# The opening of a streaming encoder: three row tiles first, three of the low parts on VectorE, the tables later, and a first piece that takes the high parts first

### What is the reference?

```
xn = rms_norm(x, norm_attn_g)            # 1,088 rows
h  = xn @ w_in                           # 1024 x 2816: q, k, v of the mixers A, C, D, B
o  = concat[A(h), B(h), C(h), D(h)]      # four kinds of attention; B, C, D add bias tables
x  = x + o @ w_out
x  = x + swiglu(rms_norm(x, norm_ffn_g)) # hidden width 2816
y  = rms_norm(x, final_norm_g)
```

### What was edited?

At the beginning every queue and engine handles tiles 0 to 2 first. The gain comes in on ScalarE's queue; slabs 0 and 1 are loaded right behind tile 2, and the tables behind tile 5. Slab 0 is cast to its high part on ScalarE. The low parts of halves 3, 4 and 5 (of tiles 1 and 2) are subtracted on VectorE, the others stay on GpSimd. Fill 0 stands right behind the transposes of tile 2 and does eight high x high matmuls, then eight with the low part of the slab, then eight with the low part of x, and waits for each operand when it comes to it. The strips follow fills 2, 3 and 4, and have a place of their own in memory, so that a copy no longer waits for their store.

```
-            load_x(0)   gain_attn   load_x(1)   load_x(2)
-            tables, select           load_win(0)   load_win(1)   load_x(3..8)
-            gain_ffn, sinks, subln, lam_in           load_win(2)
+            load_x(0)   load_x(1)   load_x(2)   load_win(0)   load_win(1)   load_x(3..5)
+            tables, select           load_x(6..8)   load_win(2)
+            gain_ffn, sinks, subln, lam_in           # (these two blocks in short form)
...
+                    if n == 0:
+                        pe.wait_ge(xhi_ready, 6)
+                        pe.wait_ge(win_hi_ready, 1)
...
+                    if n == 0:
+                        for d in steps:
+                            pe.matmul(bank(b, width), win_hi[:, slot, d], xhi[:, d, at:at + width], start=d == 0, stop=False)
+                        pe.wait_ge(win_split, 1)
+                        for d in steps:
+                            pe.matmul(bank(b, width), win_lo[:, slot, d], xhi[:, d, at:at + width], start=False, stop=False)
+                        pe.wait_ge(xlo_ready, low_count(5))
+                        pe.wait_ge(xlo_dve_ready, len(LO_ON_DVE))
+                        for d in steps:
+                            mm = pe.matmul(bank(b, width), win_hi[:, slot, d], xlo[:, d, at:at + width], start=False,
+                                           stop=d == ND - 1)
+                        mm.then_inc(fill_ready, 1)
+                        return
...
-            for j in range(NT):
+            for j in range(3):
                 first_turn(j)
-                if j == 2:
+            fill(0)
+            first_turn(3)
+            for j in range(4, NT):
+                first_turn(j)
+                fill(j - 3)
+                if j == 5:
                     pe.wait_ge(select_in, 16 * 8)
-                if j in (2, 3, 4):
-                    strip(j - 2)
-                if j >= 3:
-                    fill(j - 3)
+                if j in (5, 6, 7):
+                    strip(j - 5)
...
+            for j in range(3):
+                first_square(j)
+            act.wait_ge(win_loaded, 16)
+            act.copy(win_hi[:, 0], win_raw[:]).then_inc(win_hi_ready, 1)
+            for j in range(3):
+                first_high(j)
+            for j in range(3, 6):
+                first_square(j)
+            copy_fill(0)
+            first_high(3)
+            for j in range(4, NT):
+                first_high(j)
+                if j + 2 < NT:
+                    first_square(j + 2)
+                if j - 3 < 5:
+                    copy_fill(j - 3)
...
+            first_scale(0)
+            first_scale(1)
+            dve.wait_ge(gain_in, 16)
+            first_gain(0)
+            first_scale(2)
+            first_gain(1)
+            dve.wait_ge(win_hi_ready, 1)
+            dve.tensor_tensor(win_lo[:, 0], win_raw[:], win_hi[:, 0].bitcast(F32), ALU.subtract).then_inc(win_split, 1)
+            first_gain(2)
+            for t in LO_ON_DVE:
+                first_low(t)
+            split_win(1)
+            first_scale(3)
+            first_scale(4)
+            first_gain(3)
+            split_win(2)
+            first_scale(5)
+            for j in range(4, NT):
+                first_gain(j)
+                if j + 2 < NT:
+                    first_scale(j + 2)
+                if j in (5, 6, 7):
+                    copy_strip(j - 5)
...
+            for j in range(3):                            # GpSimd
+                inverse_root(j, 0, sq_done, ms_done, rstd_ready)
+            for t in range(3):
+                first_low(t)
+            for j in range(3, 6):
+                inverse_root(j, 0, sq_done, ms_done, rstd_ready)
+            for j in range(3, NT):
+                first_low(2 * j)
+                first_low(2 * j + 1)
+                if j + 3 < NT:
+                    inverse_root(j + 3, 0, sq_done, ms_done, rstd_ready)
```

More of the change, by code:

```diff
@@ L396, in build @@
         table = place_at(S1 + 4352 + 4 * STRIP, "table", [P, 4, 8])
-        strips = place_at(S1 + 2176, "strips", [P, 3, STRIP])
+        strips = place_at(31232, "strips", [P, 3, STRIP])
         WO_AT = {5: (27648, 28672), 0: (2048, 5120), 1: (3072, 6144), 4: (1024, 4096), 6: (7168, 8192),
@@ L445, in build @@
         xlo_ready = sem("xlo_ready")
+        xlo_dve_ready = sem("xlo_dve_ready")
         win_loaded = sem("win_loaded")
@@ L511, in build @@
         gain_fin_in = sem("gain_fin_in")
+        gain_in = sem("gain_in")
         sq3_done = sem("sq3_done")
@@ L569, in wait_batch, with low_count, wait_low @@
                 eng.wait_ge(o_copied, o_index[n] + 1)
+        LO_ON_DVE = (3, 4, 5)
+        def low_count(t):
+            return sum(k not in LO_ON_DVE for k in range(t + 1))
+        def wait_low(eng, t):
+            if t in LO_ON_DVE:
+                eng.wait_ge(xlo_dve_ready, LO_ON_DVE.index(t) + 1)
+            else:
+                eng.wait_ge(xlo_ready, low_count(t))
         def win_source(s):
@@ L658, in _ @@
             load_x(0)
-            sp.dma_start(gain_attn[:], norm_attn_g.rearrange("l (d p) -> p (l d)", p=P),
-                         allow_slow_non_contiguous=True).then_inc(consts_in, 16)
             load_x(1)
             load_x(2)
+            load_win(0)
+            load_win(1)
+            for j in range(3, 6):
+                load_x(j)
             sp.dma_start(table[0:32, 0], t5_bias).then_inc(select_in, 16)
@@ L669, in _ @@
                 sp.dma_start(select[0:n, c], bias_select[c, 0:n]).then_inc(select_in, 16)
-            load_win(0)
-            load_win(1)
-            for j in range(3, NT):
+            for j in range(6, NT):
                 load_x(j)
+            load_win(2)
             sp.dma_start(gain_ffn[:], norm_ffn_g.rearrange("l (d p) -> p (l d)", p=P),
@@ L678, in _ @@
             sp.dma_start(lam_in[:], bass.AP(c_lambda.tensor, 0, [[0, P], [1, 128]])).then_inc(consts_in, 16)
-            load_win(2)
             sp.wait_ge(strip_copied, 3)
@@ L842, in fill @@
                         pe.wait_ge(fill_done, n - 2)
-                    if f.slabs:
+                    if n == 0:
+                        pe.wait_ge(xhi_ready, 6)
+                        pe.wait_ge(win_hi_ready, 1)
+                    elif f.slabs:
                         pe.wait_ge(win_split, f.slabs[-1] + 1)
@@ L848, in fill @@
                     at, width = CHUNKS[f.at]
+                    if n == 0:
[11 more added lines that the diff above has]
+                        return
                     if n < NE:
-                        pe.wait_ge(xlo_ready, (6, 12, 18)[f.at])
+                        pe.wait_ge(xlo_ready, low_count((5, 11, 17)[f.at]))
                     for d in steps:
@@ L1165, in copy_fill @@
                     if n == first_fill("k", m):
-                        if m == "A":
-                            act.wait_ge(strips_out, 16)
                         if m == "B":
@@ L1196, in copy_fill, with first_square, first_high @@
                 ins.then_inc(fill_done, 1)
[L1198 to L1209, removed]
+            act.dma_start(gain_attn[:], norm_attn_g.rearrange("l (d p) -> p (l d)", p=P),
+                          allow_slow_non_contiguous=True).then_inc(gain_in, 16)
+            def first_square(j):
+                act.wait_ge(x_loaded[j], 16)
+                if j:
+                    act.wait_ge(sq_done, j)
+                square(j, x_in[:, j], squares, j, sq_done)
+            def first_high(j):
+                for t in (2 * j, 2 * j + 1):
+                    high_part(t, xg1[:, t % 4], xhi, xg_ready, xhi_ready)
+            for j in range(3):
[14 more added lines that the diff above has]
+                    copy_fill(j - 3)
             act.wait_ge(lam_step, 2)
@@ L1390, in split_win, with first_scale, first_gain, first_low @@
                 split_raw(raw[:], win_hi[:, s % 3], win_lo[:, s % 3], win_hi_ready, s + 1, win_split)
[L1392 to L1406, removed]
+            def first_scale(j):
+                scale_rows(j, x_in[:, j], xs1[:, j % 3], rstd_ready, j, xs_ready, xt_ready)
+            def first_gain(j):
+                for t in (2 * j, 2 * j + 1):
+                    if t >= 4:
+                        wait_low(dve, t - 4)
+                    gain(t, 0, gain_attn, xg1[:, t % 4], 2 * NT, xt_ready, xlo_ready, xg_ready)
+            def first_low(t):
+                j, half = t // 2, t % 2
+                to = (slice(None), slice(4 * half, 4 * half + 4), slice(j * P, j * P + P))
+                dve.wait_ge(xhi_ready, t + 1)
+                dve.tensor_tensor(xlo[to], xg1[:, t % 4].rearrange("p (q n) -> p q n", n=P), xhi[to].bitcast(F32),
+                                  ALU.subtract).then_inc(xlo_dve_ready, 1)
+            first_scale(0)
[21 more added lines that the diff above has]
+                    copy_strip(j - 5)
+            dve.wait_ge(consts_in, 64)
             for k in range(2):
@@ L1656, in low_part, with first_low @@
```

(10 more changed lines are left out.)

### What did one profiled run look like?

The page is one execution under the profiler, slowest core; times in us unless marked ns, Lnnn a source line. Parts: engine busy times, 40 slices in busy tenths (PEclk is TensorE's granted clock), DMA queues, the critical chain, the costliest instruction groups (busy, mean ns, idle before and its releaser), DMA issues.

```text
span 1497.0 us, 23064 instructions
## 1 busy us (share of the span) xinstructions
PE 1450.3 (97%) x8862; PEld 1283.4 (86%) x8862; DVE 690.2 (46%) x1267; ACT 417.2 (28%) x1036; POOL 273.9 (18%) x428
## 2 busy tenths in 40 slices
PE   5999999999999989999999999999999999999996
PEld 4988887787878867778989899999999998989895
DVE  6326754665625245445452525344444434352516
ACT  4223445555546676533101010101000000101013
POOL 6324654443422121225000000000000000000002
PEclk8999999999999999999999999999999999999998
DMA  5321102100021023020411101011111110100003
GB/s 176 111 72 47 29 16 75 42 17 15 15 75 33 28 61 139 4 68 1 141 57 29 56 28 56 28 56 42 42 48 39 53 55 29 56 28 28 0 0 134
DMA packets 90480, 75.91 MB, mean 51 GB/s; under 512 B 5671, under 2 KB 83016, under 8 KB 90396
## 3 DMA queue, kind: packets, MB, share of 16 engines
q1 hardware_dynamic: 90412, 75.00, 16.3%
HBM read 64.06 MB, written 10.77 MB: 50 GB/s over the span
## 4 chain that ended last, share of the span: by engine, by line
PE 92%; DVE 3%; ACT 2%; POOL 1%; issue 1%; DMA 1%; SPq 0%; POOLq 0%; DVEq 0%; ACTq 0%
PE acc L799 26%; PE acc L801 25%; PE acc L800 24%; PE acc L946 6%; PE acc L970 3%; PE acc L1008 3%; PE acc L992 2%; PE acc L814 1%; PE acc L1116 1%; DVE low_z L1438 1%; DVE acc L1441 1%; DMA x_in<-in_x_prompt_dram 1%; PE acc L865 0%; PE acc L884 0%; POOL xlo L1655 0%
## 5 line engine op out<-in xcount | busy, mean ns | idle before, releaser
L799 PE MATMUL acc<-ohi,gu_hi 128*128 128x384 f32 (+1 forms) x1056 | 344.3, 326 | 1.8 <-issue 1.8
L801 PE MATMUL acc<-ohi,gu_lo 128*128 128x384 f32 (+1 forms) x1056 | 344.2, 326 | 0.0
L800 PE MATMUL acc<-olo,gu_hi 128*128 128x384 f32 (+1 forms) x1056 | 344.0, 326 | 0.0
L1318 ACT ACTIVATE silu<-acc 128x384 f32<-128x384 f32 (+1 forms) x66 | 31.2, 473 | 638.6 <-PE acc L801 638.6
L799 PEld LDWEIGHTS acc<-ohi,gu_hi 128*128 128x128 f32 x1056 | 198.2, 188 | 2.7 <-issue 2.2
L800 PEld LDWEIGHTS acc<-olo,gu_hi 128*128 128x128 f32 x1056 | 198.2, 188 | 0.4
L801 PEld LDWEIGHTS acc<-ohi,gu_lo 128*128 128x128 f32 x1056 | 198.2, 188 | 0.0
L1575 DVE TENSOR_TENSOR prod<-acc,silu 128x384 f32<-128x384 f32 (+1 forms) x66 | 35.3, 535 | 336.7 <-ACT silu L1318 336.7
L1595 DVE TENSOR_TENSOR x<-acc,x 128x512 f32<-128x512 f32 x198 | 134.5, 688 | 69.2 <-PE acc L801 64.4
L1646 POOL TENSOR_SCALAR meansq<-sumsq 128x1 f32<-128x1 f32 (+1 forms) x27 | 9.8, 364 | 800.6 <-ACT sq_junk L1144 768.6
L799 PE MATMUL acc<-xhi,win_hi 128*128 128x384 f32 (+1 forms) x384 | 133.4, 347 | 6.7 <-POOL xlo L1655 3.6
(11 more groups left out here) (207 smaller groups left out, 2441.2 us busy)
## 6 DMA issues: line engine op xcount, KB each, us to landing
win_raw<-in_w_in_dram SPq DMA_DIRECT2D x22, 512.0 KB, 3.9
gu_raw<-in_w_gate_dram SPq DMA_DIRECT2D x22, 512.0 KB, 3.9
gu_raw<-in_w_up_dram SPq DMA_DIRECT2D x22, 512.0 KB, 4.7
down_raw<-in_w_down_dram SPq DMA_DIRECT2D x22, 512.0 KB, 4.0
x_in<-in_x_prompt_dram SPq DMA_DIRECT2D x8, 512.0 KB, 6.8
wo_raw<-in_w_out_dram SPq DMA_DIRECT2D x8, 512.0 KB, 4.4
x<-in_x_prompt_dram SPq DMA_DIRECT2D x8, 512.0 KB, 5.5
out_dram<-k_rows SPq DMA_DIRECT2D x10, 256.0 KB, 2.2
```

What stands on the lines that cost most here:

```text
L799: pe.matmul(out, a_hi, b_hi, start=first, stop=False)
L800: pe.matmul(out, a_hi, b_lo, start=False, stop=False)
L801: return pe.matmul(out, a_lo, b_hi, start=False, stop=last)
L1318: act.activation(silu[:, q % 2, 0:n], bank(2 * (q % 2), n), ACT.Silu).then_inc(silu_done, 1)
```

### How fast was the old version?

| What | Value |
|---|---|
| median time of 3 runs | 1500.61 us (1497.7 to 1502.89) |
| span of the profiled execution | 1497.0 us; that execution has no other time on record |
| TensorE (PE) busy in the whole span | 1450.3 us, 97% |
| VectorE / ScalarE / GpSimd busy | 690.2 / 417.2 / 273.9 us |
| PE in the chain that ended last | 92% |
| PE busy from 0 to 10, 10 to 20, 20 to 26 us | 1.94, 5.93, 2.42 us |
| PE busy from 50 to 60, 60 to 72, 72 to 90 us | 10.00, 12.00, 17.41 us |

### What happened to the run time?

The kernel needs nearly the same time, 0.22% more.

The changed kernel takes 1502.34 us (median of 20 runs, 1498.82 to 1505.45); the kernel before takes 1497.84 us (median of 20 runs, 1494.58 to 1502.92). The ratio of the runs is 1.0022, with a 95% interval of 1.0011 to 1.0032: slower, by some 3.3 us (the two medians alone differ by 4.5 us, which is 1.0030). The profiled execution after has a span of 1502.4 us, of which PE is busy for 1454.0 us.

What follows compares the result with a forecast made beforehand. The prediction took TensorE to bound the kernel from fill 0's start: 8.5 us from the earlier start, less 1 us given back behind it, makes 7.5 us, so 1493 us, with a range of 1488.5 to 1499 us.

Steps and rivals of the forecast that it cites:

- would start near 17.3 us: Start of fill 0: high x high can start near 17.3 us in place of 25.82, 8.5 us earlier.
- their low operands: In fill 0: the two low operands are wanted 2.6 and 5.2 us later; VectorE should have them by then.
- about 1 us for waits behind fill 0: Behind fill 0: tile 3's gain, slab 2's split and tile 5's low part for fill 3 give back about 1 us.
- TensorE is busy without a gap once fill 0 has started: From fill 0's start in the kernel before: PE busy 7.00 of 7.00 us, later 10.00 of 10.00.
- its case for the other side: Around fills 1 to 3: late tiles stall PE 7 us or more, longer half clock; about 1502 us; slower: 0.04.
- any slowdown: Whole kernel: the outcome "slower" was given a chance of 0.04.
- tile 5's low part: Before fill 3: needed soon after fill 2 ends, at 2.93 us a tile on GpSimd; within the 1 us allowed.
- the forecast 7.5: Whole kernel: net gain of 8.5 - 1 = 7.5 us, so 1493 us.
- strips, transposes and matmuls keep their number: On TensorE: their number is unchanged, so nothing else leaves PE; no time was set for it.

### Why was the prediction wrong?

**What was right.** The prediction said that fill 0 (the first piece of the projection) would start near 17.3 us in place of 25.82, 8.5 us earlier. It started at 16.84, 9.0 us earlier, and the three groups of its matmuls didn't wait for their low operands.

**The step that failed.** The prediction allowed about 1 us for waits behind fill 0 and so came to 1493 us. The waits were the outcome. It read from the kernel before that TensorE is busy without a gap once fill 0 has started, and took the pieces behind fill 0 to run nearly so again. Before fill 3, the first piece that needs the low part of tile 5, TensorE stood idle for 5.4 us, and since the granted clock had fallen to 0.50 in that time, fill 3 took 6.1 us where it takes 4.3 to 4.4 at the full clock. That is 7.2 us out of the 9.0 in one place. The prediction did name a part of the way: its case for the other side was that tiles come late because VectorE waits in program order, that TensorE stalls 7 us or more around fills 1 to 3 and stays longer at the half clock, with a time of about 1502 us. It gave any slowdown a chance of 0.04. It priced tile 5's low part by its duration (2.93 us on GpSimd) and did not follow the instructions that stand ahead of it on ScalarE and GpSimd. That its 1502 us lies so near the measured 1502.34 is in part luck: its sums start from 1500.61 us, the median of three runs, where twenty give 1497.84, so the case meant a loss of 1.4 us and the measured one is 3.3.

**The main cause.** The change puts the square of a tile right behind the high cast of the tile two before it (ScalarE; before, it stood ahead of that cast), the root of a tile right behind the low part of the tile three before it (GpSimd), and the scaling of a tile ahead of the gain of the tile just before it (VectorE). So the low part of tile 4 waits for the root of tile 6, that for tile 6's square, and that for the cast of tile 4 on ScalarE; VectorE can't apply tile 5's gain before it has scaled tile 6. Each turn of this loop goes through all three engines (31.05, 36.66 and 42.71 us, about 5.8 us a tile), though all three have idle time in it (from 33 to 40 us VectorE is busy for 2.95, ScalarE for 3.32 and GpSimd for 4.57 of 7.00 us). With the squares and roots of tiles 6 to 8 moved right behind those of tiles 3 to 5, into time in which ScalarE and GpSimd were idle (3.77 us from 20.3 and 3.43 us from 22.6 in the changed kernel), and nothing else changed, the wait before fill 3 fell from 5.4 to 0.25 us, and the kernel took 1494.39 us, 0.9970 of the kernel before (0.9955 to 0.9985; its median beside these runs was 1499.74 us), against 1.0022 (1.0011 to 1.0032) for the change as it was. So the loop turned a gain of some 4.5 us into a loss of some 3.3; that the gain without it falls short of the forecast 7.5 is owed to the terms further down. The Trainium skill, page "PSUM — Partial Sum Buffer", section "Engine vs sequencer instructions", says that the queues of ScalarE, VectorE and GpSimd are strict FIFO; the trace agrees: GpSimd had the high part of tile 4 by 32.27 us and began its low part at 34.20, behind the root of another tile.

**The half clock.** With thirty extra matmuls in the wait before fill 3 and nothing else changed, the granted clock stayed at 1.00 (2.4 GHz) and from the start of fill 3 to that of the strip behind it 4.39 us passed, against 6.14: of the 7.2 us, 1.75 are the clock's. The times do not resolve it (1.0012 of the kernel before, 0.9996 to 1.0028); the trace does.

**A term that was left out.** The prediction said that strips, transposes and matmuls keep their number, so nothing else leaves TensorE. Their number is the same, but two of the three strips had run in idle time before. The kernel before had them here, ahead of its fill 0 at 25.82 us (timeline, TensorE):

```profile
14.27 1.07 PE L828 MATMUL acc<-select,table 32*4 32x384 f32 x2
...
20.80 1.44 PE L828 MATMUL acc<-select,table 32*4 32x384 f32 x2
```

Behind fills 2 and 3 they stand on the path, 0.74 us each from their start to that of the next transposes, and so do the transposes of tile 3, about 0.9 us: together 2.4 us.

**A smaller one.** The third strip, later by 21 us, holds back the queue that loads the slabs: the strips' store is issued at 58.02 us in place of 36.88, and slab 3 is split from 72.42 in place of 64.23. Fill 9 waits 1.75 us for it (timeline of the changed kernel, VectorE and TensorE):

```profile
72.42 0.70 DVE L1416 CAST win_hi<-win_raw 128x1024 fp32r<-128x1024 f32 x1 [11.45 <-DMA win_raw<-in_w_in_dram]
...
74.48 0.41 PE L813 MATMUL acc<-xhi,win_hi 128*128 128x384 f32 x1 [1.75 <-issue]
```

With slab 3's load alone moved ahead of that wait for the strips, fill 9's wait was gone, and the kernel took 1.0015 of the kernel before (1.0003 to 1.0028): a part of the loss, not its main cause. The times alone do not part 1.0015 from 1.0022; the wait that is gone from the trace does.

**The account.** 9.0 us gained at fill 0; lost again 5.4 and 1.75 (fill 3), 2.4 (strips, transposes), 1.75 (fill 9) and 0.5 (transposes of tile 5, which waited for VectorE): 11.8, so 2.8 us worse. The attention began 3.6 us later, 91.17 against 87.58 us; the ratio says 3.3 us. Some 0.8 us of small gaps are not accounted for one by one.

### What carries over to other kernels?

An earlier start is worth what the next piece that needs new data can keep of it: go on with the sum to the first few consumers behind it, and for each of their operands write down what stands ahead of it in every engine's program, not only how long it takes. Where a lookahead step (a square, a root, a scaling of a later tile) is put between an older tile's steps on several engines, the engines can wait for each other in a ring although all have idle time; run such small steps well ahead, in the idle time, or behind the older tile's work. And before calling an instruction's move free, see whether it left idle time and came to stand on the path.

### What was not expected of the hardware?

The time that fill 0 spends at the half pace differs between executions. In the changed kernel its third group of eight matmuls still takes 1.92 us, where the trace of the kernel with thirty extra matmuls ahead of fill 3 has

```profile
16.92 2.93 PE L868 MATMUL acc<-xhi,win_hi 128*128 128x384 f32 x8 [3.35 <-ACT xhi L1189]
19.64 1.66 PE L871 MATMUL acc<-xhi,win_lo 128*128 128x384 f32 x8
21.14 1.55 PE L875 MATMUL acc<-xlo,win_hi 128*128 128x384 f32 x8
```

in the same place, ahead of the extra matmuls: from the first group's start to the third's 4.22 us, against 5.28. From its first matmul to the transposes behind it fill 0 took 7.05 us in the changed kernel, and in the traces of the four edited kernels 6.98 (slab 3's load early), 6.33 (squares and roots early), 5.82 (both of these) and 5.61 (extra matmuls). The record of the granted clock also says 1.00 from 10 to 26 us in the changed kernel, while eight matmuls of 384 columns take 2.93 us there, close to twice the 1.55 us of the fast group; in the trace with the extra matmuls the same 2.93 us stand under a recorded 0.50 (17 to 19 us). That early in an execution the pace of the matmuls is the safer reading. About 1.4 us of any single comparison of two openings can come from this.

The low part of a slab took 1.23 us on VectorE while GpSimd had nothing to do (slab 3 in the changed kernel). While GpSimd subtracted low parts it took 1.31 us (slab 0) and 2.19 us (slab 2) there, and 3.95 us (slab 2) in the kernel with the squares and roots and slab 3's load early. GpSimd's two subtractions beside slab 2 took 3.85 us in the first of these and 2.52 us in the second. In these traces one and the same operation had no fixed price while the other engine was at work.
